# One stream of router weights for prompt tiles 1 to 3, a later index, and a shorter closing of the key choice

## What was changed

The router of tiles 1, 2 and 3 becomes one part (`r1`, steps 36 to 66): three norms, then each of the eight weight blocks is loaded once and multiplied with all three tiles. `w_peer_q` is laid out anew on the host, so that a block holds two heads for half of the rows, and two blocks finish two heads. Scores follow tile by tile. The index moves from steps 100 to 160 to steps 206 to 266, the threshold search from 166 to 351 to 271 to 351, the choices of experts of tiles 2 and 3 forward. `sel` has 11 steps where it had 5, with fewer passes over the 2056 scores; mixer A starts five steps later. The dot's hidden rows are computed at each tile's first step, where they were copied.

```diff
-        SHARES = [(38, 54, 3, 4), (100, 160, 2, 3), (167, 184, 1, 2), (258, 275, 1, 2), (362, 480, 3, 5), (480, 496, 1, 2), (SEQ, STEPS, 1, 2)]
+        SHARES = [(38, 66, 3, 4), (206, 266, 2, 3), (362, 480, 3, 5), (480, 496, 1, 2), (SEQ, STEPS, 1, 2)]
...
+        MN = 6 * 3
+        MK = 10
+        MJ, MS = MN + 6 * 4 + 5, 5
-        chain_b = [(f"b{b}", 36 + 55 * b, 36 + 55 * b + 50, MB) for b in range(NB)]
+        chain_b = [(f"b{b}", 62 + 52 * b, 62 + 52 * b + 50, MB) for b in range(NB)]
...
-        chain_t = [("top", 166, 351, 2 * (NBIT + 1) + 4)]
-        chain_a = [("c0b", 0, 36, MC), ("r1", 38, 54, MR), ("c1", 54, 98, MC), ("idx", 100, 160, NB * MI), ("rows", 160, 164, 6),
-                   ("y0", 164, 167, 3), ("r2", 167, 184, MR), ("c2", 184, 244, MC), ("r3", 258, 275, MR), ("c3", 275, 351, MC),
-                   ("sel", 351, 356, 10), ("a_init", 356, 357, 2), ("y1", 357, 359, 3)]
-        at = 361
+        chain_t = [("top", 271, 351, 2 * (NBIT + 1) + 4)]
+        chain_a = [("c0b", 0, 36, MC), ("r1", 36, 66, MJ), ("c1", 66, 110, MC), ("r2", 110, 114, MS), ("c2", 114, 158, MC),
+                   ("r3", 158, 162, MS), ("c3", 162, 206, MC), ("idx", 206, 266, NB * MI), ("rows", 266, 270, 6), ("y0", 270, 273, 3),
+                   ("sel", 351, 362, MK), ("a_init", 362, 363, 2), ("y1", 363, 365, 3)]
+        at = 366
...
-        for t in range(1, NTILE):
-            for c, k in enumerate(marks(f"r{t}", 6, KD)):
-                weights[k].append(("w", t, c))
+        for c in range(KD):
+            weights[marks("r1", MN + 6 * (c // 2) + 2 * (c % 2), 1)[0]].append(("w", 1, c))
+        for c, k in enumerate(marks(f"r{NTILE - 1}", 6, KD)):
+            weights[k].append(("w", NTILE - 1, c))
...
+            def route_prompt():
...
+                for c in range(KD):
+                    if c and c % 2 == 0:
+                        pe.wait_ge(S["q_kept"], 2 + c // 2)
+                    r = place_of["w", 1, c]
+                    pe.wait_ge(landed[r], landing["w", 1, c])
+                    for half in range(2):
+                        for t, (bank, at) in zip(range(1, NTILE - 1), ((3, 0), (3, 2 * P), (5, 0))):
+                            for x, h, cols in in_block(c)[4 * half:4 * half + 4]:
+                                to = at + h % 2 * P
+                                last = te.matmul(ps[bank][:, to:to + P], ring[r][:, cols], h2Ts[t][:, x, :],
+                                                 start=(x == 0 and to == 0), stop=(x == KD - 1), skip_group_check=True)
...
+                yield from score_tile(1, qpT)
...
             def chosen_keys():
...
-                v.tensor_scalar(greater, scores, first, None, ALU.is_ge)
-                settle()
-                yield
-                v.tensor_reduce(trial_sum[0:NTOK], greater, AX, ALU.add)
-                settle()
+                v.scalar_tensor_tensor(order, scores, first, one.broadcast_to([NTOK, n]), ALU.is_ge, ALU.mult, accum_out=trial_sum[0:NTOK])
+                settle()
+                yield
...
-                v.tensor_scalar(greater, scores, first, None, ALU.is_gt)
                 v.tensor_scalar(equal, scores, first, None, ALU.is_equal)
...
-                v.tensor_reduce(trial_sum[0:NTOK], greater, AX, ALU.add)
-                settle()
-                v.tensor_scalar(trial_sum[0:NTOK], trial_sum[0:NTOK], -1.0, float(KTOP_S), ALU.mult, ALU.add)
-                yield
                 v.tensor_tensor_scan(order, equal, equal, 0.0, ALU.add, ALU.max)
...
+                v.scalar_tensor_tensor(left_out, scores, first, none.broadcast_to([NTOK, n]), ALU.is_le, ALU.mult, accum_out=trial_sum[0:NTOK])
+                settle()
+                v.tensor_scalar(trial_sum[0:NTOK], trial_sum[0:NTOK], 1.0 / NONE, float(KTOP_S - n), ALU.mult, ALU.add)
...
                 v.scalar_tensor_tensor(equal, order, trial_sum[0:NTOK], equal, ALU.is_le, ALU.mult)
-                settle()
-                v.tensor_tensor(greater, greater, equal, ALU.add)
...
-                v.tensor_scalar(i_row[0:NTOK, 0:PAST].rearrange("t (j p) -> t p j", j=PART), greater[:, 0:PAST].rearrange("t (p j) -> t p j", j=PART), -NEG, NEG, ALU.mult, ALU.add)
+                v.scalar_tensor_tensor(i_row[0:NTOK, 0:PAST].rearrange("t (j p) -> t p j", j=PART), equal[:, 0:PAST].rearrange("t (p j) -> t p j", j=PART), -NONE,
+                                       left_out[:, 0:PAST].rearrange("t (p j) -> t p j", j=PART), ALU.mult, ALU.add)
...
-                        v.tensor_copy(h_now[:], hbuf[:])
+                        v.scalar_tensor_tensor(h_now[:], xall[:, t, :], stat[:, 56 + t:57 + t], g_ffn[:], ALU.mult, ALU.mult)
...
+    arrays["w_peer_q"] = _np.ascontiguousarray(arrays["w_peer_q"].reshape(2, 4, P, 4, 2 * DK).transpose(3, 0, 2, 1, 4)).reshape(D, PH * DK)
```

More of the change, by code:

```diff
@@ L39 @@
 TAKEN = -3e38
+NONE = -2.0 ** 100
 G = HA // KVA
@@ L221, in program @@
         s_pk = X.view(2 * PH, NK)
+        h2Ts = [h2T, h2T] + [Region(SPK_AT + i * D, SPK_AT + 2 * D).view(KD, P) for i in range(2)]
+        qpTs = [qpT, qpT] + [Region(BESIDE + i * D, X_END).view(PH, P) for i in range(2)]
         NC = 4 * TK + 4 * (TK - 4)
@@ L406, in program @@
         pages[MIXED_AT + AHEAD].append(("b", 0))
-        pages[88].extend((("i", 0), ("i", 1)))
+        pages[marks("r3", MS - 1, 1)[0] + 4 * AHEAD].extend((("i", 0), ("i", 1)))
         pages[marks("a_init", 0, 1)[0] + AHEAD].extend((("k", 0), ("v", 0)))
@@ L428, in program, with weights_used, in_block @@
             place_of[what], landing[what] = r, count[r]
-        def weights_used(what):
-            return KD * ((NTILE if what[1] == NTILE - 1 and what[0] == "w" else what[1])) + what[2] + 1
+        BLOCKS = [("w", 0), ("w", 1), ("o", NTILE - 1), ("w", NTILE - 1)]
+        def weights_used(kind, t, c=KD - 1):
+            return KD * BLOCKS.index((kind, t)) + c + 1
+        def in_block(c):
+            return [(4 * (c % 2) + x, 2 * (c // 2) + i, slice((2 * x + i) * P, (2 * x + i + 1) * P)) for x in range(4) for i in range(2)]
         def advance(k, parts):
@@ L635, in load_batch @@
                         pool.wait_ge(S["i_turned"], 4 * (b - 1))
+                    else:
+                        pool.wait_ge(S["routed"], 16)
                     load_pages(kidx[b % 2], a["cache_a_kidx"].rearrange("a (s j) c -> (a s) (j c)", j=PART), b, S[f"kidx_in{b % 2}"])
@@ L661, in _ @@
                     elif kind_ != "v":
-                        pool.wait_ge(S["w_used"], weights_used(fetched[f - NRING]))
+                        pool.wait_ge(S["w_used"], weights_used(kind_, t_, n_))
                     elif on_dve(x):
@@ L902, in keep_q @@
                 def keep_q(j, bank):
-                    act.wait_ge(S["w_used"], KD * (t + 1) if t < NTILE - 1 else KD * (NTILE + 1))
+                    act.wait_ge(S["w_used"], weights_used("w", t))
                     sc(qpT[:, 4 * j:4 * j + 4, :], ps[bank][:].rearrange("p (h k) -> p h k", h=4), ACT.Copy).then_inc(S["q_kept"], 1)
[L906 to L912, removed]
                 for c in range(KD):
@@ L917, in route, with keep_scores @@
                 keep_q(1, 5)
-                yield
-                keep_s(0, 3)
-                yield
-                keep_s(1, 5)
-                yield
[L923 to L926, removed]
+                yield from keep_scores(t, packed)
+            def keep_scores(t, packed=False):
+                for j in range(4):
+                    yield
+                    act.wait_ge(S["routed"], 4 * t + j + 1)
+                    hold(act, S["chosen"], t + 1)
+                    rows, x, bank = slice(0, P), 4 * j, (3, 5)[j % 2]
+                    if packed:
+                        rows, x = slice(NTOK * (j // 2), NTOK * (j // 2) + NTOK), 4 * (j % 2)
+                    sc(s_pk[rows, x:x + 4, :], ps[bank][rows, :].rearrange("p (h k) -> p h k", h=4), ACT.Copy).then_inc(S["s_kept"], 1)
+                yield
+            def route_prompt():
+                for t in range(1, NTILE - 1):
+                    yield from norm(t, h2Ts[t][:].rearrange("p c k -> p (c k)"))
+                    yield
+                    act.wait_ge(S["h_turned"], t + 1)
+                    for j, bank in enumerate((3, 5)):
+                        last = sc(h2Ts[t][:, 4 * j:4 * j + 4, :], ps[bank][:].rearrange("p (c k) -> p c k", c=4), ACT.Copy)
+                    last.then_inc(S["h2T"], 1)
+                    yield
+                for p in range(4):
+                    for _ in range(5):
+                        yield
+                    act.wait_ge(S["w_used"], weights_used("w", 1, 2 * p + 1))
+                    for t, (bank, at) in zip(range(1, NTILE - 1), ((3, 0), (3, 2 * P), (5, 0))):
+                        last = sc(qpTs[t][:, 2 * p:2 * p + 2, :], ps[bank][:, at:at + 2 * P].rearrange("p (h k) -> p h k", h=2), ACT.Copy)
+                    last.then_inc(S["q_kept"], 1)
+                    yield
+                yield from keep_scores(1)
```

(104 more changed lines are left out.)

## The program it belongs to

```python
# sample, mixer A: every query keeps the best 256 of its 2056 keys
sc = where(causal, index_scores(qi, wi, ki_all), -inf)
_, idx = lax.top_k(sc, 256)
out_a = attend_selected(qa, k_g, v_g, idx <= qpos)      # over the gathered keys only

# PEER, per block xb of 128 tokens
q = (xb @ w_peer_q).reshape(128, 8, 2, 64)              # the router; w_peer_q is 1024 x 1024 f32
s = einsum('thpd,hpnd->thpn', q, peer_sub_keys)
sv, si = lax.top_k(s, 16)                               # then top 16 of the 16 x 16 sums
e, g = experts, softmax gates                           # 8 heads x 16 experts for each token
act = gelu(einsum('td,thkd->thk', xb, peer_u[e]))
y = einsum('thk,thkd->td', g * act, peer_v[e])          # rows of 1024 f32 each
```

## Baseline

| what | value |
|---|---|
| median of 3 runs | 2140.02 us (2136.72 to 2142.18) |
| the profiled execution's own time | 2139.44 us |
| span of the profiled execution | 2137.6 us |
| TensorE / VectorE / ScalarE / GpSimd busy | 79% / 75% / 47% / 58% |
| moved by DMA | 695.64 MB, 325 GB/s over the span |
| granted TensorE clock, mean | 0.84 of full speed |

### Its profile

One profiled execution on the slowest core, in us unless ns is written; L12 is line 12 of the kernel. 1 busy time (PEld: TensorE's weight loads), 2 busy tenths in 40 slices (PEclk: granted clock), 3 DMA queues, 4 the chain that ended last, 5 costly groups with the idle time before them and its releaser, 6 DMA issues.

```text
span 2137.6 us, 26214 instructions
## 1 busy us (share of the span) xinstructions
PE 1692.2 (79%) x8918; PEld 1246.1 (58%) x8918; DVE 1610.0 (75%) x3641; ACT 997.0 (47%) x1711; POOL 1244.0 (58%) x1251
## 2 busy tenths in 40 slices
PE   7997799855977978987977977947887887754577
PEld 3554565624755766775655755736666656543455
DVE  2455676488898898789896796897989989687541
ACT  1223334204454533565776676843443543243446
POOL 1000000057777777777777676766677777767774
PEclk9998589877987977998988988967987987865658
DMA  7000300179999999999999999998999999999998
GB/s 281 17 21 13 89 1 31 50 277 386 409 408 409 408 378 409 409 380 410 408 408 410 408 408 403 409 355 325 411 390 392 411 412 372 386 409 371 410 409 321
DMA packets 191574, 695.64 MB, mean 325 GB/s; under 512 B 26193, under 2 KB 28625, under 8 KB 188369
## 3 DMA queue, kind: packets, MB, share of 16 engines
q0 software_dynamic: 178608, 674.33, 80.0%
q1 hardware_dynamic: 12832, 19.65, 3.1%
HBM read 690.14 MB, written 3.76 MB: 325 GB/s over the span
## 4 chain that ended last, share of the span: by engine, by line
PE 28%; DVE 27%; DMA 16%; POOL 15%; issue 7%; DVEq 4%; ACT 4%; ACTq 0%; POOLq 0%
POOL region L682 13%; DMA region<-in_peer_v,region 11%; DVE region L1690 8%; DVEq L1097 4%; DMA region<-in_peer_u,region 4%; DVE xall L1701 3%; PE ps L2037 3%; PE ps L2230 3%; PE ps L1722 3%; PE ps L2054 1%; DVE tables L1690 1%; POOL tables L682 1%; ACT region L1086 1%; PE ps L1890 1%; DVE region L1275 1%
## 5 line engine op out<-in xcount | busy, mean ns | idle before, releaser
L682 POOL DMA_INDIRECT region<-in_peer_u,region x507 | 519.4, 1024 | 606.2 <-DVEq L1097 439.1
L2230 PE MATMUL ps<-ident,region 128*128 128x128 f32 x3312 | 551.8, 324 | 247.8 <-ACT region L1086 214.9
L1690 DVE SCALAR_TENSOR_TENSOR region<-region,h_now 128x1024 f32<-128x1024 f32 x507 | 613.6, 1215 | 163.0 <-DMA region<-in_peer_u,region 152.8
L682 POOL DMA_INDIRECT region<-in_peer_v,region x571 | 575.2, 1007 | 186.9 <-issue 156.8
L1086 ACT ACTIVATE region<-region 128x1024 f32<-128x1024 f32 x414 | 471.6, 1144 | 421.9 <-DMA region<-in_peer_v,region 414.5
L2230 PEld LDWEIGHTS ps<-ident,region 128*128 128x128 f32 x3312 | 462.2, 168 | 345.8 <-ACT region L1086 279.5
L2037 PE MATMUL ps<-w_uk_s,region 128*128 128x512 f32 x544 | 268.3, 617 | 1.7 <-ACT region L946 1.6
L1701 DVE SCALAR_TENSOR_TENSOR xall<-region,xall 128x1024 f32<-128x1024 f32 x157 | 201.9, 1286 | 18.5 <-issue 1.7
L2037 PEld LDWEIGHTS ps<-w_uk_s,region 128*128 128x128 f32 x544 | 96.0, 197 | 72.5 <-issue 68.7
L946 ACT ACTIVATE region<-ps 128x512 f32<-128x512 f32 x136 | 79.7, 586 | 86.1 <-PE ps L2037 80.2
L1690 DVE SCALAR_TENSOR_TENSOR tables<-tables,h_now 128x1024 f32<-128x1024 f32 x69 | 83.9, 1216 | 28.3 <-DMA tables<-in_peer_u,region 26.4
(11 more groups left out here) (404 smaller groups left out, 2739.6 us busy)
## 6 DMA issues: line engine op xcount, KB each, us to landing
region<-in_w_peer_q POOLq DMA_DIRECT2D x31, 512.0 KB, 13.4
region<-in_peer_v,region POOLq DMA_INDIRECT x571, 11.0
region<-in_peer_u,region POOLq DMA_INDIRECT x507, 10.8
region<-in_w_in POOLq DMA_DIRECT2D x8, 882.0 KB, 13.4
region<-in_w_peer_q SPq DMA_DIRECT2D x8, 512.0 KB, 4.7
region<-in_x_turned SPq DMA_DIRECT2D x5, 512.0 KB, 3.5
region<-in_w_out SPq DMA_DIRECT2D x2, 1024.0 KB, 11.9
region<-in_w_out SPq DMA_DIRECT2D x1, 2048.0 KB, 17.5
```

Of the source, the lines that this page charges most:

```text
L682: pool.indirect_dma_start(ring[r][:], None, table, bass.IndirectOffsetOnAxis(ap=experts[:, t, n:n + 1], axis=0)).then_inc(landed[r], 16)
L1690: v.scalar_tensor_tensor(ring[r][:], ring[r][:], 1.0, h_now[:], ALU.mult, ALU.mult, accum_out=acts[:, t % 2, n:n + 1]).then_inc(S["u_done" ...
L2230: last = te.matmul(ps[6 + c // 4][:, (c % 4) * P:(c % 4 + 1) * P], ring[r][:, c * P:(c + 1) * P], ident[:], is_transpose=True, start=(m == ...
```

## Expected

From about 440 us on, transfers of gathered expert rows were taken to set the pace in undisturbed stretches, at 409 and 407 GB/s. 2140 - 20.5 - 9 + 8 + 4 gave about 2122 us, expected between 2100 and 2145.

## Timing with the edit

New time over old: 1.0069, so slower.

The changed kernel takes 2154.92 us (median of 10 runs, 2141.42 to 2162.12); the kernel before took 2139.34 us beside it (10 runs, 2135.79 to 2144.28). The ratio is 1.0069 with a 95% interval of 1.0048 to 1.0090: the change makes the kernel some 15 us slower. The profiled execution of the changed kernel took 2149.42 us with a span of 2147.6 us, 10.0 us above the span before.

A forecast was written before the change was run, and what follows sets the result against it.

The forecast's parts named there:

- Minus 20.5 for the 16 weight loads: Router of tiles 2 and 3: 16 weight loads, 8.4 MB, no longer fetched, 20.5 us less at 409 GB/s.
- Minus 9 for the closing of the key choice: 1418 to 1490 us: fewer passes over 2056 scores, across 11 steps, return about half of 18 us lost, 9 us.
- Plus 8 for the late choice: Sample's choice of experts five steps later: GpSimd, already waiting 6.36 us, may let the ring drain, 8 us more.
- Plus 4 for the squeezed search: Threshold search in 80 steps instead of 185: ScalarE should still fit, with some stalls, 4 us more.
- The other way that the prediction named: GpSimd blocked some 20 us, search stalls 16 us, no closing gain: about 2150 us; chance of slower 0.12.

## Looking back

### Why the prediction was wrong

The prediction was 2122 us; the kernel took 2154.92 us. The main cause of the slowdown is that mixer A and all behind it, with it the choice of the sample's experts, stand five steps later. Put into the kernel before alone, this shift made it 15.5 us slower (2156.46 against 2140.95 us), as much as the whole change; taken out of the changed kernel alone, it brought 2135.18 us, level with the kernel before. What the change gains elsewhere (20.5 and 12.1 us) is spent at the new places of the router, the index and mixer B's batches (27.9 us in the trace), so that the cost of the shift is what is left.

Below, transfer time lost is the time by which a stretch of a trace falls short of 409 GB/s: (409 - its GB/s) / 409 of its length.

*Minus 20.5 for the 16 weight loads was right.* The transfers do set the pace, and with the loads put back the changed kernel took 22 us more (2176.70 us).

*Minus 9 for the closing of the key choice was right, a little small.* The transfer time lost in steps 351 to 385 fell from 17.8 to 5.7 us, by 12.1 us. Mixer A's later start does not explain it: with that shift alone the kernel before lost 18.9 us there. The passes over the 2056 scores fell only from 20.1 to 16.4 us of VectorE, since the new passes with two tensors or a sum take 2.34 to 3.63 us where the ones that they replace took 1.28 to 2.38; so most of that gain should come from the 11 steps. That split was not tested.

*Plus 8 for the late choice was mis-sized.* The mechanism was the one named: GpSimd's one in-order queue of gathers stands behind the choice, for 19.93 us where it was 6.36. But 8 us was put down without working out the delay. Five steps of 2.66 us (the 76 steps of the search took 202 us) are 13.3 us, and nearly all of it is paid, because GpSimd was already waiting before the change. In the kernel before, whose wait lies between 1919.17 and 1925.53 us, the transfers that had been issued kept 411 GB/s up to 1925 us and fell to 305 GB/s behind it, as these two stretches show: what they could cover was used up.

```profile
1920.00:1925.00 5.00, 0.00 (x0) 0.00 (x0) 4.59 (x9) 0.37 (x2) 0.00 (x0) 0.50 1.03 411
1925.00:1930.00 5.00, 4.02 (x22) 4.03 (x23) 4.78 (x10) 5.00 (x6) 3.38 (x4) 0.56 0.86 305
```

The 13.57 us of longer wait are matched by 12.3 us more of lost transfer time (4.9 to 17.2 us in steps 500 to 576), and by the 15.5 us of the shift alone.

*Plus 4 for the squeezed search was too much.* ScalarE went from 70% to 90% busy there, and the transfers stayed at 409 GB/s: nothing was lost.

*The step that failed outright is one that the prediction left out.* It priced what the change removes and left the places it moves to at no cost. With the late shift undone the kernel should then have gained the 20.5 and 12.1 us, and it gained nothing measurable (ratio 0.9991, 0.9972 to 1.0010). In the changed kernel, steps 36 to 112 lose 10.2 us more than before and steps 206 to 275 lose 24.2 us more, against 6.5 us less in steps 112 to 206, where the index was before: 27.9 us net. In the trace with the late shift undone, the same three stretches lose 35.6 us net. At the largest of these places, 12.21 us of GpSimd's idle time in one wait, a closing batch of mixer B meets the end of the index on TensorE, and the load of the next batch's pages holds up every gather behind it. Two ways of moving mixer B took this loss away there and brought it back elsewhere. With its batches at the old steps, the first one met the shared router on TensorE (27.5 us lost in steps 36 to 112, 10.3 us in 206 to 275), and the kernel took 2160.62 us. With four batches slightly denser and the late part undone, steps 262 to 275 lost nothing and steps 112 to 206 lost 13.6 us, at 2137.12 us.

*The other way that the prediction named came near the time for half of its reasons.* It had GpSimd blocked for some 20 us, the search stalling VectorE for 16 us and no gain at the closing, about 2150 us in all. The 20 us came (19.93). The stall and the missing gain did not; the cost of the new places, which it did not have, stood in for them. That its sum lies close to 2154.92 us is luck.

The booking of the two traces thus closes: minus 20.5 for bytes and minus 12.1 at the closing, plus 12.3 at the late choice, plus 27.9 at the moved router and index, plus 2.4 for the remaining stretches, give the 10.0 us between the profiled spans. The medians lie 15.6 us apart; the 5.6 us between the two figures are in no trace. What stays open: how much of the 27.9 us is forced by the shared router (its buffers hold the place of the index's keys until its scores are done, at step 162 in this plan, so the index cannot return to its old steps as the plan stands), and whether some layout of the batches avoids it. The two layouts that were tried did not; no other was, and the index was not moved alone.

### What to carry to other kernels

Look for waits that the kernel already has on the engine that issues everything: there the transfers in flight may already be used up, and a delay of what releases the wait is paid nearly in full. Here 13.57 us of longer wait cost 12.3 us of transfer time. Where one queue issues everything in order, book each stretch as transfer time lost, and price both the places that work leaves and those it arrives at. Move the release of the queue's next blocking load together with the rest, or the gain of fewer bytes may be spent in waits, as it was here.

### What the runs showed that was not expected

TensorE was slowest where a closing needed it most. From 1150 to 1162 us of the changed kernel it was busy 1.97 and then 1.15 of 6 us, since two thirds of the rows were VectorE's and the closing batch waited for VectorE (8.49 us in one wait); the granted clock was 0.50 there, the lower of its two levels (1.2 GHz), and still 0.50 from 1168 to 1174, when the closing's matmuls had begun. These are that wait in TensorE's timeline, and stretches of 6 us:

```profile
1160.85 0.42 PE L2121 MATMUL ps<-ident,region 128*64 128x128 f32 x1 [8.49 <-DVE region L1490]
```

```profile
1150.00:1156.00 6.00, 1.97 (x8) 1.57 (x8) 5.65 (x7) 0.33 (x1) 4.78 (x5) 0.50 0.98 352
1156.00:1162.00 6.00, 1.15 (x5) 0.73 (x5) 5.66 (x9) 0.00 (x0) 4.78 (x5) 0.50 0.91 315
...
1168.00:1174.00 6.00, 5.31 (x19) 3.55 (x18) 5.79 (x9) 4.99 (x6) 4.47 (x6) 0.50 1.01 399
1174.00:1180.00 6.00, 6.00 (x32) 4.00 (x31) 5.90 (x7) 0.16 (x1) 2.54 (x3) 0.90 1.02 408
1180.00:1186.00 6.00, 6.00 (x34) 5.01 (x34) 3.67 (x6) 0.00 (x0) 0.00 (x0) 0.67 0.15 61
```

The eight transposes of one row took 1.97 us at 1150 us, and 1.04 us at 1196 us with the clock at 1.00, the higher level (2.4 GHz). Whether a faster clock there would have shortened GpSimd's wait was not tested.
